# Moving the second norm's adaLN work ahead of the S5 gate, and loading the gate's weights in two pieces

## The edit

- The eight adaLN blocks of the second norm get their two buffers where the S5 input tables (`rt`) were, memory that is free during attention; the norm's scratch moves elsewhere. The first load is issued among the attention's bias loads, the second behind them.
- VectorE takes the first block ahead of attention's last result and the second just behind it. The other six blocks, 54 instructions, are spread evenly ahead of the first seven evictions of the output projection; their column sums move accordingly.
- The gate's weights come in two loads of two jobs each, into the whole of a slot (`ctmp` moves out), are split twice, and the output projection's first two loads follow as soon as those slots are free. `turn` counts loads where there were jobs.
- The order of channel copies, high and low parts and splits around the gate is changed on ScalarE and VectorE, with the Sigmoid table loaded ahead.
- The first feed-forward pair is taken together over five input tiles instead of six.

```diff
+def turn(n):
+
+    return n if n < J_GLU + 2 else n - 2
+
...
 
-    if J_GLU <= n < J_OUT:
-        return 4
     if any(first <= n < first + KD for first in J_DOWN):
...
         tm = [at(f"tm{q}", 78 + 4 * q, [P, 2, 4, P]) for q in range(4)]
-        cp_at = [[base + 2.25 * i for i in range(4)] for base in (94, 140.75, 149.75)]
+        cp_at = [[94 + 2.25 * i for i in range(4)], [140.75, 143, 151.75, 154], [146.25, 148.5, 157.25, 159.5]]
         cp_at.insert(1, [137.5, 73.5, 75.75, 103])
...
 
-        ctmp = [w[:, 4:, :].rearrange("p k c -> p (k c)")[:, 0:4 * (STEPS + 1) * CH].rearrange("p (k j c) -> p k j c", k=4, c=CH) for w in w_raw]
+        ctmp = [at(f"ctmp{i}", 113.25 + 2.25 * i, [P, 4, STEPS + 1, CH]) for i in range(2)]
 
...
         sig = [at(f"sig{i}", 64 + 2 * i, [P, TOK]) for i in range(2)]
-        ada_w2 = [at(f"ada_w2{i}", 8 * i, [P, KD, ADA]) for i in range(2)]
+        ada_w2 = [at(f"ada_w2{i}", 105.25 + 8 * i, [P, KD, ADA]) for i in range(2)]
         ada_acc2 = [[at(f"ada_acc2{i}{r}", 48 + 2 * i + r, [P, ADA]) for r in range(2)] for i in range(2)]
...
 
-        nt1 = [at(f"nt1{i}", (105, 107, 119)[i], [P, TOK]) for i in range(3)]
-        hf1 = [at(f"hf1{i}", 109 + 2 * i, [P, TOK]) for i in range(2)]
-        sq_later = [at(f"sq_later{i}", 113 + 2 * i, [P, TOK]) for i in range(2)]
-        sq_acc = at("sq_acc", 117, [P, TOK])
+        nt1 = [at(f"nt1{i}", (128, 130, 132)[i], [P, TOK]) for i in range(3)]
+        hf1 = [at(f"hf1{i}", kb, [P, TOK]) for i, kb in enumerate((134, 68))]
+        sq_later = [[at(f"sq_later{k}{i}", kb + 2 * i, [P, TOK]) for i in range(2)] for k, kb in enumerate((122, 113))]
+        sq_acc = [at(f"sq_acc{k}", kb, [P, TOK]) for k, kb in enumerate((126, 117))]
         hid_hi = at("hid_hi", 32, [P, FH, TOK], F32R)
...
             if n < J_OUT:
-                return t["s5_w_glu"][n - J_GLU]
+                return t["s5_w_glu"][2 * (n - J_GLU):2 * (n - J_GLU) + 2].rearrange("j p k c -> p j k c")
             if n < J_UP[0]:
...
 
+        MIX_SUMS = {1: 2, 2: 3, 3: 4, 4: 5, 6: 6}
+
...
 
-                wait_pos(sp_e, w_lo_ready, n - 1)
-                sp_e.dma_start(w_raw[n % 2][:, 0:depth(n), :], weights_of(n)).then_inc(raw_in[n % 2], 16)
+                wait_pos(sp_e, w_lo_ready, turn(n) - 1)
+                dst = w_raw[n % 2][:, 0:depth(n), :]
+                if J_GLU <= n < J_OUT:
+                    dst = dst.rearrange("p (j k) c -> p j k c", j=2)
+                sp_e.dma_start(dst, weights_of(n)).then_inc(raw_in[n % 2], 16)
 
...
                     lay_out(*LAY_OUT[n])
+                if n == 21:
+                    mix_load(0)
+            sp_e.wait_ge(cp_done, 8)
+            mix_load(1)
             for q in (2, 3):
...
 
-            sp_e.wait_ge(a_o, TILES // 2)
-            mix_load(0)
-            mix_load(1)
-            for n in range(J_GLU + 2, JOBS):
+            mix_load(2)
+            mix_load(3)
+            for n in range(J_OUT, JOBS):
                 load(n)
-                if n == J_GLU + 3:
-                    mix_load(2)
-                    mix_load(3)
                 if J_OUT + 4 <= n < J_OUT + KD:
...
 
-            sp_e.wait_ge(w_lo_ready, JOBS)
+            sp_e.wait_ge(w_lo_ready, turn(JOBS))
             for c in range(RING_EARLY, RING_EARLY + 2):
...
                     if j == 0:
-                        nc.gpsimd.tensor_copy(sq_acc[:, :], sq_later[0][:, :]).then_inc(n_add, 1)
+                        nc.gpsimd.tensor_copy(sq_acc[k - 1][:, :], sq_later[k - 1][0][:, :]).then_inc(n_add, 1)
                     else:
                         g.wait_ge(n_add, (KD - 1) * (k - 1) + j)
-                        nc.gpsimd.tensor_tensor(sq_acc[:, :], sq_acc[:, :], sq_later[j % 2][:, :], ALU.add).then_inc(n_add, 1)
+                        nc.gpsimd.tensor_tensor(sq_acc[k - 1][:, :], sq_acc[k - 1][:, :], sq_later[k - 1][j % 2][:, :], ALU.add).then_inc(n_add, 1)
 
...
                 a.wait_ge(job_done, n + 1)
-                if n + 2 < JOBS:
+                if n == J_GLU + 1:
+                    split(J_OUT)
+                elif n + 2 < JOBS and n not in (J_GLU, J_GLU + 2):
                     split(n + 2)
...
                 u, k = n % 2, depth(n)
-                a.wait_ge(raw_in[u], 16 * (n // 2 + 1))
+                a.wait_ge(raw_in[u], 16 * (turn(n) // 2 + 1))
                 nc.scalar.activation(w_hi[u][:, 0:k, :], w_raw[u][:, 0:k, :], ACT.Copy).then_inc(w_hi_ready, 1)
...
             outputs(2)
+            split(J_GLU)
             ya_high(1)
...
-
-            split(J_GLU)
-            split(J_GLU + 1)
+            preload(ACT.Sigmoid)
             ya_high(2)
             ya_high(3)
+            split(J_GLU + 1)
 
...
                         a.wait_ge(evac[j % 2], (first + j) // 2 + 1)
-                        square(k, j, sq_later[j % 2])
+                        square(k, j, sq_later[k - 1][j % 2])
             x_stage(J_OUT, 1)
...
                 u, k = n % 2, depth(n)
-                v.wait_ge(w_hi_ready, n + 1)
+                v.wait_ge(w_hi_ready, turn(n) + 1)
                 nc.vector.tensor_tensor(w_lo[u][:, 0:k, :], w_raw[u][:, 0:k, :], w_hi[u][:, 0:k, :].bitcast(F32),
...
 
+            def product(e, w, sums, done, k):
+
+                out = sums[k % 2][:, :]
+                if k == KD:
+                    v.wait_ge(done, PRODUCTS * e + KD)
+                    ins = nc.vector.tensor_tensor(sums[0][:, :], sums[0][:, :], sums[1][:, :], ALU.add)
+                elif k < 2:
+                    ins = nc.vector.tensor_scalar(out, w[:, k, :], cond[:, k:k + 1], None, ALU.mult)
+                else:
+                    v.wait_ge(done, PRODUCTS * e + k - 1)
+                    ins = nc.vector.scalar_tensor_tensor(out, w[:, k, :], cond[:, k:k + 1], out, ALU.mult, ALU.add)
+                ins.then_inc(done, 1)
+
...
 
-                for k in range(KD):
-                    out = sums[k % 2][:, :]
-                    if k < 2:
-                        ins = nc.vector.tensor_scalar(out, w[:, k, :], cond[:, k:k + 1], None, ALU.mult)
-                    else:
-                        v.wait_ge(done, PRODUCTS * e + k - 1)
-                        ins = nc.vector.scalar_tensor_tensor(out, w[:, k, :], cond[:, k:k + 1], out, ALU.mult, ALU.add)
-                    ins.then_inc(done, 1)
-                v.wait_ge(done, PRODUCTS * e + KD)
-                nc.vector.tensor_tensor(sums[0][:, :], sums[0][:, :], sums[1][:, :], ALU.add).then_inc(done, 1)
+                for k in range(PRODUCTS):
+                    product(e, w, sums, done, k)
 
...
+
+            def mix_part(i):
+
+                m, k = 2 + i // PRODUCTS, i % PRODUCTS
+                w, sums = ada_w2[m % 2], ada_acc2[m % 2]
+                if k == 0:
+                    v.wait_ge(ada_m_in[m % 2], 16 * (m // 2 + 1))
+                    v.wait_ge(ada_red, HALF0 + ADA_IN + m - 1)
+                product(m, w, sums, ada_v, k)
 
...
                 for j in range(KD):
-                    if first == J_OUT and j < KD - 2:
-                        mix_step(2 + j)
+                    if first == J_OUT:
+                        total = PRODUCTS * (ADA_MIX - 2)
+                        for i in range(min(total * j // (KD - 1), total), min(total * (j + 1) // (KD - 1), total)):
+                            mix_part(i)
                     if first == J_DOWN[0] and 1 <= j <= 6:
...
                     result_low(n // 8 - 1)
+            mix_step(0)
             result_full(HEADS // 2 - 1)
...
-
-            for q in range(4):
-                if q < 2:
-                    mix_step(q)
-                if q == 2:
-                    low(J_GLU)
-                    low(J_GLU + 1)
+            mix_step(1)
+
+
+            def channels(q):
                 v.wait_ge(y_tr, q + 1)
...
+
+            def channels_low(q):
                 v.wait_ge(ya_h, q + 1)
                 nc.vector.tensor_tensor(ya_lo[:, q, :], ya[:, q, :], ya_hi[:, q, :].bitcast(F32), ALU.subtract).then_inc(ya_l, 1)
+            for q in range(2):
+                channels(q)
+                channels_low(q)
+            low(J_GLU)
+            for q in (2, 3):
+                channels(q)
+            for q in (2, 3):
+                channels_low(q)
+            low(J_GLU + 1)
             for k in range(4):
                 u = k % 2
-                low(J_GLU + k + 2)
                 v.wait_ge(evac[u], (J_GLU + k) // 2 + 1)
...
                 nc.vector.tensor_tensor(mixa_lo[:, k, :], sig[u][:, :], mixa_hi[:, k, :].bitcast(F32), ALU.subtract).then_inc(glu_l, 1)
+                if u:
+                    low(J_OUT + k // 2)
             x_stage(J_OUT, 16)
...
                 wait_pos(pe, evac[u], n // 2)
-                pe.wait_ge(w_lo_ready, n + 1)
+                pe.wait_ge(w_lo_ready, turn(n) + 1)
                 for i in range(k):
...
                     wait_pos(pe, evac[(n + u) % 2], (n + u) // 2)
-                    pe.wait_ge(w_lo_ready, n + u + 1)
```

(34 more changed lines are left out.)

## The computation

```python
def _trunk(x, c, ...):
    cond = jax.nn.silu(c)
    for layer in range(DEPTH):
        mod = cond @ ada_w[layer] + ada_b[layer]
        sh_m, sc_m, g_m, sh_f, sc_f, g_f = jnp.split(mod, 6, axis=-1)
        h = _modulate(_rms_norm(x, norm_mix_g[layer]), sh_m, sc_m)
        y = _mixer_ab(h, ...)          # layer 0; layer 1: _mixer_cd
        x = x + g_m[:, None, :] * y
        h = _modulate(_rms_norm(x, norm_ffn_g[layer]), sh_f, sc_f)
        x = x + g_f[:, None, :] * _channel_mixer(h, ...)

def _mixer_ab(h, ...):
    u, q, k, v = jnp.split(h @ w_in, ...)
    y = gelu(s5(u))                                    # T x 512
    y_a = y * jax.nn.sigmoid(y @ w_glu + b_glu)        # the gate
    y_b = attention(q, k, v)                           # T x 512
    return jnp.concatenate([y_a, y_b], axis=-1) @ w_out
```

## Where the time went without the edit

| | |
|---|---|
| time, median of 3 runs | 891.21 us (889.7 to 891.52) |
| the profiled execution's own time | 892.64 us |
| its span on the slowest core | 890.8 us (cores: 881.0 to 890.8) |
| mean granted TensorE clock of the cores | 0.979 to 0.990 |
| TensorE busy | 843.5 us, 95% of the span |
| VectorE busy | 542.9 us, 61% |
| ScalarE busy | 312.1 us, 35% |
| GpSimd busy | 184.8 us, 21% |
| read from HBM | 158.11 MB, 178 GB/s over the span |

### Its profile

The page is one execution under the profiler, slowest core; times in us unless marked ns, Lnnn a source line. Parts: engine busy times, 40 slices in busy tenths (PEclk is TensorE's granted clock), DMA queues, the critical chain, the costliest instruction groups (busy, mean ns, idle before and its releaser), DMA issues.

```text
span 890.8 us, 17628 instructions; the slowest of 8 cores (881.0 to 890.8 us)
## 1 busy us (share of the span) xinstructions
PE 843.5 (95%) x7376; PEld 706.3 (79%) x7376; DVE 542.9 (61%) x1004; ACT 312.1 (35%) x529; POOL 184.8 (21%) x314
## 2 busy tenths in 40 slices
PE   4899999899989989999999999999999999899998
PEld 3577877566867877888888888888888899889998
DVE  1789758688278766777777738777753132244420
ACT  4366334467535235433331124443433201120000
POOL 3800078888000221111110001111112400000000
PEclk9999999999989979999999999999999999999999
DMA  8943322567434752555575544555544495989940
GB/s 264 337 149 109 106 89 65 128 138 162 98 137 154 248 170 79 191 204 206 210 259 204 209 151 171 193 176 181 199 147 128 159 299 160 303 276 323 316 143 21
DMA packets 44671, 161.78 MB, mean 182 GB/s; under 512 B 6160, under 2 KB 10672, under 8 KB 38192
## 3 DMA queue, kind: packets, MB, share of 16 engines
q1 hardware_dynamic: 44400, 160.05, 55.7%
q10 hardware_dynamic: 192, 0.61, 0.4%
HBM read 158.11 MB, written 0.43 MB: 178 GB/s over the span
## 4 chain that ended last, share of the span: by engine, by line
PE 82%; DVE 7%; DMA 5%; ACT 3%; issue 3%; SPq 1%; DVEq 0%; ACTq 0%
PE pj L1397 49%; PE pj L1384 8%; PE pa L1384 4%; PE pb L1384 4%; DMA ada_w<-in_ada_w 2%; PE pj L1415 2%; DVE ada_acc L963 2%; PE pj L1803 1%; DVE w_lo L952 1%; PE pn L1620 1%; DMA xT<-in_x 1%; PE pb L1422 1%; PE pj L1632 1%; PE pn L1567 1%; PE pj L1485 1%
## 5 line engine op out<-in xcount | busy, mean ns | idle before, releaser
L662 ACT ACTIVATE w_hi<-w_raw 128x1024 fp32r<-128x1024 f32 (+2 forms) x88 | 96.5, 1098 | 261.6 <-PE pj L1397 255.2
L1397 PE MATMUL pj<-h_hi,w_hi 128*128 128x512 f32 x448 | 177.6, 396 | 1.2 <-ACT gpad L889 1.2
L1397 PE MATMUL pj<-h_hi,w_lo 128*128 128x512 f32 x448 | 174.6, 390 | 0.0
L1397 PE MATMUL pj<-h_lo,w_hi 128*128 128x512 f32 x448 | 174.5, 389 | 0.0
L952 DVE TENSOR_TENSOR w_lo<-w_raw,w_hi 128x1024 fp32r<-128x1024 f32 (+2 forms) x88 | 112.6, 1280 | 83.9 <-ACT w_hi L662 83.6
L963 DVE SCALAR_TENSOR_TENSOR ada_acc<-ada_w,cond,ada_acc 128x256 f32<-128x256 f32 x216 | 111.1, 580 | 0.0
L1397 PEld LDWEIGHTS pj<-h_hi,w_hi 128*128 128x128 f32 x448 | 84.1, 188 | 22.4 <-issue 4.1
L1397 PEld LDWEIGHTS pj<-h_hi,w_lo 128*128 128x128 f32 x448 | 84.1, 188 | 18.2
L1397 PEld LDWEIGHTS pj<-h_lo,w_hi 128*128 128x128 f32 x448 | 84.2, 188 | 16.7
L636 POOL TENSOR_TENSOR hid_lo<-hidf,hid_hi 128x512 fp32r<-128x512 f32 x22 | 29.0, 1319 | 284.2 <-ACT hid_hi L894 284.2
L1397 PE MATMUL pj<-hid_hi,w_hi 128*128 128x512 f32 x176 | 70.2, 399 | 0.0
(11 more groups left out here) (334 smaller groups left out, 1445.3 us busy)
## 6 DMA issues: line engine op xcount, KB each, us to landing
ada_w<-in_ada_w SPq DMA_DIRECT2D x40, 1024.0 KB, 6.8
w_raw<-in_ffn_w_gate SPq DMA_DIRECT2D x24, 512.0 KB, 4.4
w_raw<-in_ffn_w_up SPq DMA_DIRECT2D x24, 512.0 KB, 4.8
w_raw<-in_ffn_w_down SPq DMA_DIRECT2D x16, 704.0 KB, 5.3
ring<-in_ffn_w_gate SPq DMA_DIRECT2D x17, 512.0 KB, 7.4
ring<-in_ffn_w_up SPq DMA_DIRECT2D x17, 512.0 KB, 7.9
ada<-in_ada_w SPq DMA_DIRECT2D x8, 1024.0 KB, 25.4
w_raw<-in_ab_w_in SPq DMA_DIRECT2D x16, 512.0 KB, 3.9
```

Of the source, the lines that this page charges most:

```text
L662: nc.scalar.activation(w_hi[u][:, 0:k, :], w_raw[u][:, 0:k, :], ACT.Copy).then_inc(w_hi_ready, 1)
L1397: ins = mm(acc[u], w[u][:, j, :], x(j), start=(i == 0 and p == 0), stop=(i == k - 1 and p == 2))
```

## A guess before measuring

TensorE, 95% busy, was taken as the bound. The projection's end 10.0 us earlier and 0.7 us in the feed-forward pair, less 1 us for late arrivals, became about 9.5 off 891.2: 881.7 us, between 879.0 and 885.5.

## Measured

The edit saved 0.65% of the run time.

The changed kernel takes 0.9935 of the time before, 95% interval 0.9911 to 0.9959: 5.8 us less (3.7 to 7.9), or 885.1 us against 890.9. Forecast were 881.7 us and a gain of 9.5. Some executions of either kernel ran with a lowered clock on part of the chip; every ratio here leaves them out.

What follows compares the result with a forecast made beforehand.

Steps and rivals of the forecast that it cites:

- The step that failed: Before the gate: two adaLN product blocks delay VectorE's second channel copy, so the fourth transpose waits 3.30 us; clock then 0.59.
- The step that was taken for granted: Around the gate: its weights, the low halves and first output weights arrive just in time; 1 us added for what doesn't.
- The term that was mis-sized: Ahead of the gate: the fourth transpose (1.15 us) follows the third at 253.0 and ends at 254.2.
- gate and output projection together: From 254.2: 48 gate and 192 output matmuls plus seven column sums take 57.6 us, ending at 311.8 instead of 321.8.
- the first feed-forward pair: First feed-forward pair: the gate result is ready three matmuls, 0.7 us, earlier, shortening the wait for its eviction.
- the norm: Norm between output projection and first feed-forward pair: stays as long as it was.
- waits on adaLN loads: Output projection before the change: held by adaLN loads, one of 7.94 us, that two buffers can't hide.
- The prediction's strongest rival: Attention: scores wait for two 1 MB loads among bias loads, 15.9 us; kernel about 898 us; slower given 0.03.

## Looking back

### Why the prediction was right on the direction and the range, and wrong on the cause

Terms first. The S5 output reaches the gate in four pieces. Each is transposed by TensorE once ScalarE has made its Gelu output, then copied by VectorE (the channel copy), and the gate's first matmuls wait for its high part (ScalarE) and its low part (VectorE). "The gate" below is the time from its first matmul to the output projection's first, "the stretch ahead" the time from the first attention score to the gate's first matmul. Both are means over the eight cores.

**The main cause.** The larger part of the gain is the new order around the gate: the splits of the gate's weights and the second of their low parts no longer stand between the last Gelu output and the third channel copy. With only the old order put back on the changed kernel the timed gain was gone: 1.0003 of the time before (0.9992 to 1.0013), the gate at 16.6 us, of which 3.2 were waits, against 11.7 and 0.2 with the change. On that run's slowest core ScalarE did both splits behind the last Gelu output (2.01 us), VectorE waited for the first (2.82 us) and took both low parts (2.36 us), and the third copy came 2.9 us after its transpose had ended. About 3.0 of the 4.9 us are waits, the other 1.9 are matmuls at a lowered clock behind them (0.50 over five microseconds on the slowest core). Letting the last two copies alternate with their low parts, alone, cost just 0.3 us.

**How large that part is.** The 4.9 us are likely more than the old order had cost, since in the changed kernel the splits and low parts are those of two jobs at once (2.01 and 2.36 us); in the kernel before they took 1.15 and 1.29 us. The kernel before with nothing but its first two adaLN loads issued early had this order at its old size: its gate took 15.7 us, 4.0 more than with the change, and the kernel 0.9974 of the time before. So of the timed gain of 5.8 us early loads alone gave 2.3 (0.8 to 3.8), and the rest, about 3.5, came with the remaining parts, of which only the order moved the gate. With the loads late and the blocks back between the copies, but the new order kept, the kernel still took 0.9949, a gain of 4.5 us. By these figures the two parts overlap, as 2.3 and 4.5 add up to more than 5.8; the intervals are too wide to show it.

**The step that failed: why the second channel copy was late.** The prediction said that the second channel copy, and through it the fourth transpose, was late because two blocks of adaLN products stood ahead of it, and that this wait also lowered the clock in the gate. With both blocks put back there in the changed kernel, the stretch ahead of the gate (89.2 us) and the gate (11.7 us) stayed as with the change. What had made the products, and the copy behind them, late was the landing of the first block's load: VectorE sat idle for it 5.11 us on the slowest core, 2.87 us on core 3. With the loads late again, the blocks between the copies and the new order of splits and low parts kept, the stretch ahead grew by 1.6 us and the gate by 0.6 against early loads with the same order, and the kernel took 0.9949 of the time before, which its interval (0.9924 to 0.9974) does not part from the changed kernel's 0.9935. With the loads early in the kernel before, and nothing else, no core waited ahead of the fourth transpose any more, yet the gate still took 15.7 us: the waits inside it had another cause, the order above. The row with the wait on the DMA stood in the trace of before; the prediction read the copy's start and not what had ended the idle time ahead of the products. No run had late loads with the blocks out of the copies' way, so what the blocks' place costs in that case stays open.

**The step that was taken for granted.** That the low parts would arrive just in time was right (0.20 us of waiting in the gate), but the prediction named it in passing, as a matter of counting and not as a gain of the change. It was the part of the change that gained the most.

**The term that was mis-sized: the start of the gate.** The prediction took 4.5 us off there (258.74 to 254.2), by the row of the slowest core with its 3.30 us wait. In the mean of the eight cores the stretch ahead shrank by 2.2 us: five of the eight had waited just 1.24 to 1.55 us before. It also let the fourth transpose follow the third at once, where the changed kernel runs two column sums between them: the fourth began 2.06 us after the third (253.39 to 255.45), about 1.0 us later than that. Against this it counted seven column sums behind the gate's start, where six stand. The other terms held: gate and output projection together were forecast 4.4 us shorter and became 4.1 shorter in the mean, the first feed-forward pair 0.7 and became 0.6, the norm 0 and became 0. Together the mean core gained 6.9 us and the timed kernel 5.8 (3.7 to 7.9), where 9.5 were forecast; the forecast's own terms, 10.0 less 1 plus 0.7, make 9.7. That the time fell inside the range although the cause was another is in part luck.

**Inside the 4.1 us two errors cancel.** The output projection was expected to lose its waits on adaLN loads. Before, it was idle for only 0.5 us per core: the 7.94 us load stood on the chain that ended last, but TensorE had queued work under it. After the change it was idle for 1.1 us, because the evenly spread products finish the third block only ahead of the second eviction, the fifth block's load starts only then (7.33 us), and its column sum, which stands in TensorE's order, waits up to 1.6 us. With a third buffer for these loads that wait was gone: 47.4 us on all eight cores instead of 47.4 to 50.3. And a column sum costs 0.42 us, not 0.34: one job with its sum takes 5.95 us and 24 matmuls 5.53. So the projection became 0.7 us longer, where the forecast had it 0.8 us shorter. Against that, the gate gave 4.8 us in the mean and not the 3.7 that the slowest core's 14.7 us promised, since on four of eight cores it had taken 18 us at a mean clock of 0.81.

**The other side.** The prediction's strongest rival, that the two 1 MB loads among the biases would hold attention's scores, did not happen: they cost attention nothing visible, and the stretch ahead of the gate became shorter, with 6.3 us of TensorE idle instead of 8.6. Four weight loads for the gate instead of two cost nothing either (0.9942, gate 11.7 us).

### What to carry to other kernels

When a late instruction sits behind others in an engine's queue, read what ended the idle time ahead of those others before blaming their place: here it was a load that could not be issued earlier. Then walk both helper engines' queues from the last input of a stage to its first matmul, and move everything that is not that input (splits, low parts, table loads) ahead of it or behind it; waits of 3 us there also cost 1.9 us of lowered clock in the mean over the cores. A DMA on the chain that ended last is worth only the idle time that it leaves on the engine that bounds the kernel, and on a kernel timed by its slowest core a wait is sized over all cores. When an old part is put back on a changed kernel, look whether it comes back at its old size.

### What the runs showed of the hardware

The same waits can cost very different amounts. With the old order put back, core 7 waited 3.31 us in the gate and kept the full clock of 2.4 GHz (14.9 us), while core 2 waited 3.30 us and was granted 0.81 of it in the mean (17.5 us). With early loads alone, cores 0, 3 and 5 waited 2.6 us at full clock, and core 4 waited 2.3 us at 0.80. The Trainium skill, "TensorE: Matmul & The Clock Gate", Part 1, says that the gate opens and closes on how busy TensorE has been; the stretches at 0.50 right behind the waits agree.

With a third buffer for the adaLN loads, on core 4, VectorE's products took 0.41 us each, but two took 1.91 and three took 2.31 where GpSimd added squares (1.53 us a piece). The Trainium skill, "SBUF — State Buffer", section "SBUF: two separate sides", says that VectorE operations with two SBUF inputs and GpSimd operations that read SBUF shut each other out for a whole instruction; the trace agrees, each such crossing adding about 1.1 us to VectorE's time. It cost this kernel nothing once the fifth load came in time.
